# GpSimd steps a semaphore of its own behind every expert gather

### What does this kernel compute?

```python
def block_fn(hb):
    q = (hb @ w_q).reshape(PEER_BLOCK, PEER_HEADS, 2, PEER_QDIM // 2).astype(jnp.float32)
    s = jnp.einsum('thpd,phkd->thpk', q, sub_keys.astype(jnp.float32))
    ...
    e = jnp.take_along_axis(cidx, top_pos, axis=-1)
    g = jax.nn.softmax(top_s, axis=-1)
    act = jax.nn.gelu(jnp.einsum('thkd,td->thk', u_tab[e], hb).astype(jnp.float32))
    return jnp.einsum('thk,thkd->td', (g * act).astype(hb.dtype), v_tab[e])
```

### What does the change do?

GpSimd gets a semaphore `paced` that no other engine touches. Behind each of the 576 expert gathers it increments that semaphore by one, and then waits until it has reached the number of gathers asked for so far. Nothing else changes.

```diff
         y_scaled, y_first, y_second = sem("y_scaled"), sem("y_first"), sem("y_second")
+        paced = sem("paced")
         block = ctx.enter_context(nc.Block())
...
+            steps = [0]
+
+            def step():
+
+                steps[0] += 1
+                pool.sem_inc(paced, 1)
+                pool.wait_ge(paced, steps[0])
+
             def ask_u(i):
...
                 pool.indirect_dma_start(urows[i % NU], None, peer_u,
                                         bass.IndirectOffsetOnAxis(ap=eidx[:, t, s:s + 1], axis=0)).then_inc(u_in[i % NU], 16)
+                step()
 
             def ask_v(j):
...
                 pool.indirect_dma_start(vrows[j % NV], None, peer_v,
                                         bass.IndirectOffsetOnAxis(ap=eidx[:, t, s:s + 1], axis=0)).then_inc(v_in[j % NV], 16)
+                step()
```

### What does the profiler show before the change?

How to read it: one execution, slowest core, us unless ns; L and a number is a source line. 1 busy time by engine, 2 the same in 40 slices (tenths; PEclk the granted TensorE clock), 3 DMA queues, 4 the chain that set the end, 5 groups by cost and what they waited for, 6 DMA issues and landing times.

```text
span 1311.3 us, 10791 instructions
## 1 busy us (share of the span) xinstructions
PE 1063.1 (81%) x3369; PEld 547.2 (42%) x3369; DVE 710.6 (54%) x1757; ACT 244.1 (19%) x587; POOL 576.9 (44%) x618
## 2 busy tenths in 40 slices
PE   6899888994899979969785977768777786777778
PEld 3347662662567657335332332223222232322323
DVE  2276541888033569474764747539545656543332
ACT  2112121112320203122211211211111112112101
POOL 0200001010000055666666766667666766666663
PEclk9999989997899989989886988788887998788899
DMA  9940422675036577999999999999999999999996
GB/s 322 335 165 6 144 93 73 225 250 167 1 137 221 190 289 257 374 361 337 371 371 368 382 364 364 367 373 369 385 363 377 385 372 355 371 367 365 357 408 208
DMA packets 121324, 379.90 MB, mean 290 GB/s; under 512 B 11580, under 2 KB 21048, under 8 KB 121268
## 3 DMA queue, kind: packets, MB, share of 16 engines
q0 software_dynamic: 86208, 312.92, 63.4%
q1 hardware_dynamic: 34886, 66.19, 14.7%
q10 hardware_dynamic: 174, 0.11, 0.0%
HBM read 377.59 MB, written 1.59 MB: 289 GB/s over the span
## 4 chain that ended last, share of the span: by engine, by line
PE 45%; DVE 15%; POOL 14%; issue 14%; another core or an unknown queue 5%; DMA 5%; ACT 2%; DVEq 0%; SPq 0%; ACTq 0%
PE twoD L880 10%; PE twoD L882 9%; POOL big L1009 7%; POOL big L998 6%; PE twoA L829 4%; DVE r L1513 3%; DVE best L1510 3%; DMA big<-peer_v,oT 3%; PE twoA L547 2%; PE twoD L776 2%; PE twoD L646 2%; DVE big L1702 2%; PE twoA L525 2%; DMA big<-peer_u,oT 1%
## 5 line engine op out<-in xcount | busy, mean ns | idle before, releaser
L998 POOL DMA_INDIRECT big<-peer_u,oT x232 | 220.3, 949 | 255.9 <-DVEq L1660 166.7
L1009 POOL DMA_INDIRECT big<-peer_v,oT x266 | 253.0, 951 | 161.3 <-remote 81.0
L1702 DVE CUSTOM_DVE_ANT_0 big<-big,twoA 128x1024 f32<-128x1024 f32 x128 | 153.5, 1216 | 75.2 <-DMA big<-peer_u,oT 34.0
L1702 DVE CUSTOM_DVE_ANT_0 big<-big,twoD 128x1024 f32<-128x1024 f32 x104 | 124.2, 1213 | 33.6 <-DMA big<-peer_u,oT 14.9
L880 PE MATMUL twoD<-big 128*128 128x512 f32 x176 | 103.2, 661 | 33.5 <-issue 28.0
L547 PE MATMUL twoA<-hT,big 128*128 128x288 f32 x448 | 115.8, 415 | 0.0
L882 PE MATMUL twoD<-big 128*128 128x512 f32 x176 | 98.7, 638 | 18.9 <-issue 18.9
L547 PEld LDWEIGHTS twoA<-hT,big 128*128 128x128 f32 x448 | 85.3, 194 | 27.5 <-issue 5.0
L1681 DVE TENSOR_TENSOR oT<-oT,zall 128x8 f32<-128x8 f32 (+2 forms) x40 | 6.7, 166 | 159.8 <-issue 107.0
L880 PE MATMUL twoD<-big,modT 128*128 128x512 f32 x132 | 75.7, 652 | 15.7 <-issue 10.1
L882 PE MATMUL twoD<-big,modT 128*128 128x512 f32 x132 | 72.6, 626 | 8.3 <-issue 8.2
(11 more groups left out here) (336 smaller groups left out, 1530.3 us busy)
## 6 DMA issues: line engine op xcount, KB each, us to landing
big<-w_ada SPq DMA_DIRECT2D x8, 2048.0 KB, 7.9
big<-w_in SPq DMA_DIRECT2D x5, 2048.0 KB, 8.8
big<-w_in SPq DMA_DIRECT2D x9, 1024.0 KB, 8.0
big<-w_ada SPq DMA_DIRECT2D x2, 4096.0 KB, 22.8
big<-peer_w_q SPq DMA_DIRECT2D x3, 2048.0 KB, 8.0
big<-peer_v,oT POOLq DMA_INDIRECT x266
big<-w_out SPq DMA_DIRECT2D x2, 2048.0 KB, 8.0
big<-peer_u,oT POOLq DMA_INDIRECT x232
```

Of the source, the lines that this page charges most:

```text
L998: pool.indirect_dma_start(urows[i % NU], None, peer_u, bass.IndirectOffsetOnAxis(ap=eidx[:, t, s:s + 1], axis=0)).then_inc(u_in[i % NU], 16)
L1009: pool.indirect_dma_start(vrows[j % NV], None, peer_v, bass.IndirectOffsetOnAxis(ap=eidx[:, t, s:s + 1], axis=0)).then_inc(v_in[j % NV], 16)
L1702: dve.tensor_tensor_reduce(out=urows[i % NU], in0=urows[i % NU], in1=h2tok[t][:, :], scale=1.0, scalar=0.0, op0=ALU.mult, op1=ALU.add, acc ...
```

### How long did it take before?

| what | value |
|---|---|
| median of 3 runs | 1316.8 us (1311.14 to 1317.05) |
| the profiled execution's own time | 1313.07 us |
| its span in the profile | 1311.3 us |
| granted TensorE clock, mean | 0.904 |
| TensorE matmul busy | 1063.1 us (81%) |
| VectorE busy | 710.6 us (54%) |
| GpSimd busy | 576.9 us (44%) |
| ScalarE busy | 244.1 us (19%) |
| software DMA queue (the gathers) | 312.92 MB |

### What was predicted before the run?

Transfers were taken to bound the expert stage, with GpSimd close behind; of 58 us added at 0.1 us per gather, some 10 us would be lost, giving 1326 us, between 1303 and 1362 us.

### Faster or slower?

Change in run time: +0.72%.

The changed kernel took 1324.9 us (median of 10 runs, 1322.58 to 1332.34) against 1316.1 us of the kernel before (10 runs): a ratio of 1.0072, 95% interval 1.005 to 1.0094. It is slower, by 8.8 us.

A forecast was written before the change was run, and what follows sets the result against it.

The forecast's parts named there:

- the transfers bound the stage: Expert stage: DMA engines 0.97 busy over 750 us at 368 GB/s, so transfers rather than GpSimd set the time.
- GpSimd has slack that takes up most of what is added: Expert gathers: 1.24 us apart at GpSimd's own pace against 1.43 us average, about 0.19 us spare per gather.
- 0.1 us per gather would be exposed on GpSimd: Increment and self-wait at each expert gather: 0.18 us by VectorE's price, put at 0.1 us, part hiding in the 0.30 us gap.
- a raised floor would shrink the slack: GpSimd's least gather distance rises from 1.24 us, to 1.42 us at VectorE's price; slower catching up after stalls, some 10 us lost.
- a steadier asker would shorten stalls and make the kernel faster: Fewer queued transfers shorten stalls such as VectorE's 15.73 us; time about 1300 us; chance of faster by over 0.5%: 0.22.

### Why was the prediction right in its time and wrong in its mechanism?

**The main cause of the measured 8.8 us** is that the step lengthened GpSimd's instruction stream from one to three sequencer instructions per gather (the gather, the increment, and one wait split off), and moved the wait for the free row buffer off the gather onto an instruction ahead of it. The two parts are about equally large, as far as the noise lets one say. With the same three instructions, moving the buffer's wait ahead of the gather took 2.9 us more (1326.3 to 1329.2 us, means of 12 runs each; interval 0.9 to 4.9); with two instructions, 3.7 us more (0.7 to 6.6). With the wait left on the gather, three instructions instead of one gave 1.0014 (0.9991 to 1.0038) and 1.0026 (1.0006 to 1.0046) of the time of the kernel before, some 2 to 3.5 us of 1324, and five gave 1.0083 (1.0047 to 1.0118). The sum, 5 to 7 us, is what the change cost when it was timed again (1.0040 of 1323 us is 5.3 us), and somewhat less than the first 8.8 us.

**That the change makes the kernel slower, by little: right.** Forecast 1326 us, measured 1324.9 us.

**That the transfers bound the stage, and GpSimd has slack that takes up most of what is added: the runs agree.** The DMA share went only from 0.97 to 0.95 in the 750 us window, and 1130 more instructions in the trace (11921 against 10791) cost 8.8 us. But what the slack took up was later starts after a wait, and not a longer floor.

**That 0.1 us per gather would be exposed on GpSimd: wrong, and this is the step that failed.** The price was carried over from VectorE, which idles 0.18 us between a wait on itself with an increment and the next operation (0.19 us after the change). On GpSimd it is zero outside of the stretches described below: gathers without a wait still start 1.24 us apart with 0.30 us of gap. The self-wait is carried by the next gather; the sequencer runs through the increment and the buffer's wait, 0.017 us each by the median of the records, and 376 of the 576 increments start while the gather before them still runs.

**That a raised floor would shrink the slack: the slack was lost in another place.** Of the added cost about one half sits at the waits. A gather that had to wait for its buffer started 0.27 us after the release; in the changed kernel 0.78 us, since the sequencer stands at the buffer's wait and can hand over the gather only afterwards. With the self-wait kept and the order of the two waits exchanged, it was 0.27 us again and the kernel was at 1.0014. There are 47 gaps over 0.45 us between gathers in the trace before, so some 47 x 0.51 = 24 us of later starts, as an estimate; the 2.9 to 3.7 us measured for the place say that most of that is absorbed.

The Trainium skill, "Perfetto Trace Analysis", sections "DMA Instruction — SWDGE (GPSIMD)" and "Sequencer-only Instruction (DRAIN, etc)", says that a gather asked for by GpSimd waits in a wait queue while the sequencer goes on, and that a sequencer's own instruction keeps the sequencer waiting. By that rule the second kind of wait exposes what is done after it; this trace agrees, with 0.78 against 0.27 us.

**The other half, the count, is measured but not traced to one wait.** In stretches of mostly 5 to 25 us the sequencer's semaphore instructions take 0.70 us each; there the changed kernel's gathers come to be 2.8 us apart, while the kernel before keeps 1.24 us with one instruction per gather. How many of GpSimd's semaphore instructions took 0.6 to 0.8 us between the first and the last gather differs sharply: none with two instructions per gather, at either place; 33 and 47 with three and the wait on the gather; 200 to 237 with three and the wait ahead of it; 329 and 315 with five, on and ahead. So at three instructions these steps belong to the place as much as to the count. They go along with the time, but that they cause the loss was not shown, nor what starts the stretches. With two instructions there are none, and moving the wait still cost 3.7 us, so there the later start after a release is the likelier cause.

With five instructions and the wait on the gather, 61 gaps of over 0.45 us between gathers end with nothing that the profile shows, against 7 in the kernel before and 4 and 5 with three; what makes the count cost 0.1 to 0.3% at three stays open. The instruction queue's packets of mostly 8 KB grow with the count too: 28 with one instruction per gather, 32 or 33 with two, 37 with three, 46 with five. Nine more packets for 1130 more instructions in the trace are some 65 bytes each, so by this estimate they are the added instructions themselves; whether loading them costs time was not tried.

**That a steadier asker would shorten stalls and make the kernel faster: it did not.** The idle time of VectorE ahead of its weighting line did fall, from 159.8 us in the kernel before to 90.2 us, but the time rose. In the kernel before (busy, mean ns of one | idle time before, and what ended most of it):

```profile
L1681 DVE TENSOR_TENSOR oT<-oT,zall 128x8 f32<-128x8 f32 (+2 forms) x40 | 6.7, 166 | 159.8 <-issue 107.0
```

With two or three instructions per gather this idle time is 85 to 122 us in every traced kernel with the buffer's wait ahead of the gather and 165 to 203 us with the wait on it, so it shrinks in just the kernels that are the slower ones.

So the figure was right partly by luck: a cost that is not there (the floor) was of the same size as two that the prediction did not name.

### What carries over to other kernels?

Where an instruction has two waits ahead of it, look which one it carries and which became an instruction of its own: leave the one that really blocks, here the free buffer, on the DMA itself, and put the one that is always met on the separate instruction. An increment or a wait on oneself is not free or dear by itself: one added per gather cost nothing that showed here, two cost 0.1 to 0.3%, four 0.8%, and with the blocking wait ahead of the gather, at one or two added, 0.2 to 0.4% more. And when the chain or the waits name an engine's own sequencer as releaser, look at what the sequencer was standing at before.

### What did the runs show that was not expected?

The self-wait that gives the change its name has no measurable cost: three instructions with it gave 1.0014 with the buffer's wait on the gather and 1.0040 (1.0072 in the first comparison) with the wait ahead of it, without it 1.0026 and 1.0045.

There are stretches in which VectorE, TensorE and GpSimd's sequencer advance in common steps of about 0.70 us. In the changed kernel, instructions of VectorE and TensorE start at 713.27, 713.99, 714.67, 715.39, 716.07 and 716.79 us. VectorE needed 1.41 us for a wait on itself at 1116 us of the kernel before, and GpSimd's semaphore instructions took 0.70 us instead of 0.017 us near 716 us of the changed kernel. In the kernel before, which asks for each gather with one instruction, gathers kept 1.24 us in such a stretch. Whether the recording of the trace has a part in these steps, no run here shows.

The mean granted TensorE clock was higher in the kernels with five instructions per gather (0.954 and 0.963 in the profiled runs, beside 0.904 before), and they were still the slowest, so a lower TensorE clock is not what made them slower.
